# Moving router products between the halves of a projection, and turns ahead of scores

**Profile.** One profiled execution on the slowest core, in us unless ns is written; L12 is line 12 of the kernel. 1 busy time (PEld: TensorE's weight loads), 2 busy tenths in 40 slices (PEclk: granted clock), 3 DMA queues, 4 the chain that ended last, 5 costly groups with the idle time before them and its releaser, 6 DMA issues. The chain is left out here.

```text
span 1548.7 us, 21334 instructions
## 1 busy us (share of the span) xinstructions
PE 1276.4 (82%) x6616; PEld 953.2 (62%) x6616; DVE 927.0 (60%) x1322; ACT 749.8 (48%) x1241; POOL 361.5 (23%) x338
## 2 busy tenths in 40 slices
PE   7798799979999978788786699943799999999930
PEld 1576476856666656544444477732688888888830
DVE  0827875245555545687786445546553458789827
ACT  0435562145666655678878301103432347678622
POOL 0320402013000000246456522311011112112104
PEclk9899799979999999799999799865899999999975
DMA  8410111060000000052310232214553779899924
GB/s 347 135 55 28 56 47 62 24 208 15 8 8 10 1 8 9 6 174 70 110 62 1 87 125 86 78 54 193 229 184 94 232 242 337 324 345 396 326 45 199
DMA packets 68694, 194.34 MB, mean 125 GB/s; under 512 B 26352, under 2 KB 29424, under 8 KB 56464
## 3 DMA queue, kind: packets, MB, share of 16 engines
q1 hardware_dynamic: 62112, 169.77, 29.2%
q0 software_dynamic: 6512, 23.66, 6.4%
HBM read 163.05 MB, written 30.36 MB: 125 GB/s over the span
## 5 line engine op out<-in xcount | busy, mean ns | idle before, releaser
L983 DVE TENSOR_REDUCE NB<-ps 128x1 f32<-128x1280 f32 x128 | 190.7, 1490 | 83.8 <-PE ps L1105 60.6
L1124 PE MATMUL ps<-ident,EX 128*128 128x128 f32 x960 | 143.0, 282 | 26.6 <-ACT wt L901 9.4
L1564 DVE TENSOR_TENSOR wlo<-wraw,whi 128x1024 fp32r<-128x1024 f32 x112 | 133.4, 1225 | 22.6 <-ACT whi L1664 16.7
L1798 PE MATMUL ps<-whi,xTh 128*128 128x512 f32 x352 | 140.5, 399 | 4.8 <-DVE xTl L1728 4.8
L1124 PEld LDWEIGHTS ps<-ident,EX 128*128 128x128 f32 x960 | 110.5, 145 | 54.1 <-issue 35.9
L1664 ACT ACTIVATE whi<-wraw 128x1024 fp32r<-128x1024 f32 x112 | 118.0, 1061 | 42.8 <-PE ps L1798 30.2
L1798 PE MATMUL ps<-whi,xTl 128*128 128x512 f32 x352 | 138.3, 393 | 0.0
L1798 PE MATMUL ps<-wlo,xTh 128*128 128x512 f32 x352 | 138.3, 393 | 0.0
L885 ACT ACTIVATE EX<-ps,NB 128x1024 f32<-128x1024 f32 x96 | 107.1, 1115 | 1.1
L481 PE MATMUL ps<-whi,xhi 128*128 128x512 f32 (+1 forms) x224 | 91.2, 407 | 12.2 <-POOL wlo L244 12.2
L244 POOL TENSOR_TENSOR wlo<-wraw,whi 128x512 fp32r<-128x512 f32 x32 | 49.7, 1579 | 209.6 <-ACT whi L256 209.6
(11 more groups left out here) (280 smaller groups left out, 2869.6 us busy)
## 6 DMA issues: line engine op xcount, KB each, us to landing
wraw<-in_wexp SPq DMA_DIRECT2D x84, 1024.0 KB, 9.5
wraw<-in_w_in SPq DMA_DIRECT2D x32, 256.0 KB, 4.0
row_h<-in_ada_w SPq DMA_DIRECT2D x4, 2048.0 KB, 9.3
row_l<-in_ada_w SPq DMA_DIRECT2D x4, 2048.0 KB, 9.6
adar<-in_ada_w SPq DMA_DIRECT2D x2, 3072.0 KB, 18.2
xraw<-in_xT SPq DMA_DIRECT2D x4, 1280.0 KB, 21.1
row_l<-in_w_out SPq DMA_DIRECT2D x2, 2048.0 KB, 13.9
xt<-in_x SPq DMA_DIRECT2D x8, 512.0 KB, 3.5
```

The source lines that it names most:

```text
L983: dve.tensor_reduce(NB[:, t % 4:t % 4 + 1], flat[:, T:2 * T] if t % 2 else flat[:, 0:T], AX.X, ALU.max, negate=True).then_inc(a2["mx_d"], 1)
L1124: mm = pe.transpose(ps[:, bank(slot), b * 256 + a * P:b * 256 + (a + 1) * P], EX[:, (2 * n + a) % 4, kt * P:(kt + 1) * P], ident[:, :])
L1564: eng.tensor_tensor(wlo4[:, u, :], wraw4[:, u, :], whi4[:, u, :].bitcast(F32), ALU.subtract).then_inc(a4[name], 1)
L1798: mm = pe.matmul(dst, x, y[:, u, cols], start=first and j == 0, stop=last and j == 2)
```

**Timings so far.**

| what | value |
| --- | --- |
| time, median of 3 runs | 1551.96 us (1551.57 to 1554.47) |
| the profiled execution's own time | 1550.55 us |
| its span | 1548.7 us |
| PE busy | 1276.4 us, 82% |
| PE weight loads busy | 953.2 us, 62% |
| DVE busy | 927.0 us, 60% |
| ACT busy | 749.8 us, 48% |
| POOL busy | 361.5 us, 23% |

**Computes.**

```python
def gqa_attend(q, k, v):          # per block of 128 queries
    s = einsum('bkgqd,bksd->bkgqs', qblk, k) * dh ** -0.5
    p = softmax(s, axis=-1)
    return einsum('bkgqs,bksd->bkgqd', p, v)

def diff_attend(q, k, v, lam):
    s = einsum('bhmqd,bhmsd->bhmqs', qblk, k) * dq ** -0.5
    p = softmax(s, axis=-1)
    w = p[:, :, 0] - lam * p[:, :, 1]
    return einsum('bhqs,bhsd->bhqd', w, v)
...
y = concatenate([ya, yb, yc], axis=-1) @ w_out
x = layer_norm(alpha * x + g1 * y, ln1_g, ln1_b)
h = x * (1.0 + sc2) + sh2
probs = softmax(h @ router_w, axis=-1)
```

**Modification.** The router products of token tile t - 2 are issued between the two halves of the projection of tile t. The projection waits for the first read of its PSUM banks (`y_rd`) and not for the sum behind it (`y_ev`). In the last token tile DVE does the two operations that POOL did. In the attention stage PE does a turn ahead of the scores of the same step, and DVE its low part ahead of the maximum of the same step, in all heads. ACT's program stays as it was.

```diff
 # vector, attention
+                    for r in turns_at(n, j):
+                        turn_lo(r)
                     for t in ended_at(n, j):
                         maximum(t)
                     if j in (1, 3) and n + 1 >= DU and n + 1 < UNITS:
                         ratio(n + 1, j // 2)
-                    for r in turns_at(n, j):
-                        turn_lo(r)
...
 # tensor, attention
+                    for r in turns_at(n, j):
+                        turn(r)
                     for t, part in scores_at(n, j):
                         score(t, part)
-                    for r in turns_at(n, j):
-                        turn(r)
...
 # gpsimd, projection
-            for t in range(ST):
-                if t + 1 < ST:
-                    ya_part(t + 1)
+            for t in range(ST - 1):
+                ya_part(t + 1)
...
 # vector, projection
-                ch.link(dve.tensor_tensor(res, ps[:, 2:4, :], mrow[:, 0, :], ALU.mult))
+                dve.tensor_tensor(res, ps[:, 2:4, :], mrow[:, 0, :], ALU.mult).then_inc(a3["y_rd"], 1)
+                dve.wait_ge(a3["y_rd"], t + 1)
...
+            last = (ST - 1) % 2
+            dve.tensor_tensor(x1[:, last, :], x1[:, last, :], ln1[:, 1, :], ALU.add).then_inc(a3["x1_done"], 1)
+            dve.wait_ge(a3["x1_done"], ST)
+            dve.wait_ge(a3[f"h_out{last}"], 16 * (ST // 2 - 1))
+            dve.wait_ge(a3["ht_mm"], ST - 2)
+            dve.tensor_tensor(hh[:, last, :], x1[:, last, :], mrow[:, 2, :], ALU.mult).then_inc(a3["h_mul"], 1)
             shift_h(ST - 1)
...
 # tensor, projection
                 if t:
-                    pe.wait_ge(a3["y_ev"], t)
+                    pe.wait_ge(a3["y_rd"], t)
                 for b in range(2):
                     cols = slice(b * 512, (b + 1) * 512)
+                    if b == 1 and t >= 2:
+                        route(t - 2)
                     for k in range(KD):
...
                 project(t)
                 if t:
                     turn_h(t - 1)
-                    route(t - 1)
+            route(ST - 2)
             turn_h(ST - 1)
             route(ST - 1)
```

More of the change, by code:

```diff
@@ L1213, in build @@
         a3 = {n: sem(n) for n in (
-            "c3_in", "pad_out", "xt0", "xt1", "yt_mm", "yt_hi", "yt_lo", "ya_lo", "y_mm", "y_ev", "ln_sq", "ln_rt", "x1g", "x1_done",
+            "c3_in", "pad_out", "xt0", "xt1", "y_rd", "yt_mm", "yt_hi", "yt_lo", "ya_lo", "y_mm", "y_ev", "ln_sq", "ln_rt", "x1g", "x1_done",
             "h_mul", "h_done", "x1_out0", "x1_out1", "h_out0", "h_out1", "ht_mm", "ht_cp", "lg_mm", "sm_in",
@@ L1322, in _ @@
                     dve.wait_ge(a3["c3_in"], 16 * 7)
-                ch.link(dve.tensor_tensor(res[:, :].rearrange("p (a b) -> p a b", a=2), ps[:, 2:4, :],
-                                          mrow[:, 0, :].rearrange("p (a b) -> p a b", a=2), ALU.mult))
+                dve.tensor_tensor(res[:, :].rearrange("p (a b) -> p a b", a=2), ps[:, 2:4, :],
+                                  mrow[:, 0, :].rearrange("p (a b) -> p a b", a=2), ALU.mult).then_inc(a3["y_rd"], 1)
+                dve.wait_ge(a3["y_rd"], t + 1)
                 dve.wait_ge(a3[f"xt{t % 2}"], 16 * (t // 2 + 1))
```

**Outcome.** Run time went up by 0.7%.

The kernel with the change takes 1563.86 us (median of 6 runs, 1559.42 to 1567.30) against 1552.16 us before (6 runs, 1551.52 to 1557.21). The ratio is 1.007 with a 95% interval of 1.0048 to 1.0092: slower by 11.7 us (7.5 to 14.3). The profiled execution took 1563.15 us, its span is 1561.3 us (1548.7 before).

A forecast was written before the change was run, and what follows sets the result against it. Two stages with different limits, in attention the differential heads' DVE and ACT chain from tile to tile: +19 us there, -8 us projection, -3 us grouped-query heads make +8 us, 1560 us, 8 times in 10 between 1541 and 1578.

The forecast's parts named there:

- all three terms: Differential heads about +19 us, projection about -8 us, grouped-query heads -3 us; sum +8 us.
- the two large ones: The differential heads, about +19 us, and the projection, about -8 us.
- The chain in the differential heads: Differential heads: the maximum waits for the low part, behind ScalarE's high part and the big exponential, starting 1.5 us later.
- The net of 0.8 us for each of 24 turns: Differential heads: maximum 1.5 us later, up to 0.69 us given back; net 0.8 us each, about +19 us.
- Only the turns at steps with a finished tile were counted: Differential heads: eight of ten turns of each of three heads stand at such steps, 24 turns.
- TensorE's order was taken as a small gain: Differential heads: earlier transposes on PE take back only ACT's 0.24 us of waiting.
- The projection: Projection stage: the router's wait goes and the last tile gets shorter, about -8 us.
- The last tile: Projection: two POOL operations of 2.34 us become two DVE ones of 1.23 us, 2.2 us less.
- The wait for the router's input hT: Projection: router products no longer stand behind hT's copy at a token tile's end; 5.6 us in 5 tiles goes.
- the way to come out faster: Late maxima fall into differential units' slack, PE loses bank waits, perhaps some projection clock: about 1540 us; chance of faster 0.27.
- The grouped-query heads: Turns mostly at steps without a finished maximum; going ahead of the scores only frees their bank sooner: guessed -3 us.

**Why the prediction was right, and where it was wrong inside.**

The forecast was slower, 1560 us in a range of 1541 to 1578 us; measured were 1563.86 us, 11.7 us over before. The direction and the size came out, but all three terms were too small, and the errors of the two large ones (20 us too little loss, 14 us too little gain) mostly cancelled. That the sum came so near was luck.

**Main cause.** The kernel is slower because in the differential heads VectorE's low part of a turn now stands ahead of the maximum, and TensorE's turn ahead of the scores. With both orders put back in those heads alone the kernel took 1526.4 us, 27.5 us under before, where the full change is 11.7 us over it: 39.2 us. Against these stand 21.6 us from the projection (measured with the projection's change alone, 1530.7 us against 1552.3 us) and 5.9 us from the grouped-query heads (1526.4 against 1530.7 us, each to its own runs of the kernel before). The three are differences of the same medians, so that they add up to 11.7 us is no check, and each has an uncertainty of 3 to 5 us. The traces are the check: from the last grouped-query units to the end of attention it is 287.2 us with the change and 249.1 us with the old orders in the differential heads, 38.1 us; the projection stage is 19.4 us shorter; and the grouped-query units are 6.2 us shorter than with the old orders and the same projection (283.2 us for 289.4).

**The chain in the differential heads was forecast rightly.** The prediction said that the maximum would wait for the low part, this for ScalarE's high part, and this for the big exponential of the tile before. After the change one tile follows the other in 4.56 us (maxima at 745.43, 749.99 and 754.55 us), with exactly these operations in between, where it was 3.12 and 2.57 us before. Copying the high part ahead of the big exponential, and nothing else, brought the interval to 3.33 us and the kernel from 11.7 us over to 9.6 us under before. That is 21.3 us, more than half of the loss. The Trainium skill, page "TensorE: Matmul & The Clock Gate", section "Architectural detail: the array is 16× 32×32, not 1× 128×128", calls the queues of ScalarE and VectorE strict FIFOs; the trace agrees, no maximum passes a low part that waits.

**Its size was wrong: +19 us forecast, +39.2 us measured.** Three steps of this term failed.
- The net of 0.8 us for each of 24 turns was too small. The forecast had each maximum 1.5 us later and took off up to 0.69 us, which should come back where VectorE was late. In a stretch of one unit with three such turns only 0.97 us came back (3.86 to 2.89 us) against 1.44 + 1.99 us lost in the ring. In the ring the low part is still there, only ahead of the maximum, so nothing comes back.
- Only the turns at steps with a finished tile were counted. The low part was moved ahead of the ratio too, and at step 3 that made the scaling of the second map start 3.65 us after a unit's output for 1.59 us, part of 2.79 us lost up to the first maximum.
- TensorE's order was taken as a small gain. With VectorE's order put back, the kernel took 1551.9 us for 1530.7 with the projection's change alone, so TensorE's order by itself cost 21.2 us. In it a turn waits up to 2.0 us for the bank of the turn one step earlier, 20.6 us in all, and the score products, which need no such bank, stand behind it; the clock was lower as well, and its share is not known. VectorE's order alone cost 41.6 us, both together 33.3 us over all heads, so they don't add up.

**The projection: -8 us forecast, -19.4 us in the stage's trace (-21.6 us by the times).** The last tile was right: 2.2 us forecast, and 6.2 us became 3.8 us. The wait for the router's input hT was nearly right: the forecast had 5.6 us in 5 tiles, from a window that leaves out the first ones; over the whole stage it was 8.9 us in 8 tiles, and 2.2 us of it stayed. Missing was the clock, some 10.5 us. Behind the wait and the 16-column products between two projections the next eight or so products ran at 1.2 GHz, 0.43 us apart for 0.23. With the router products between the halves the granted clock stays at 1.00 for 0.90, and a tile takes 14.4 us for 17.2. With attention as before and only the router products put back, tiles were as long as before again, at 0.90, and the kernel took 1548.7 us instead of 1530.7. The slow products were in the trace of before, and they were counted for nothing in the forecast's sum; the clock was named only as a part of the way to come out faster.

**The grouped-query heads: -3 us guessed, -5.9 us measured**, and only with both orders together. The reason given was that the turns stand mostly at steps without a finished tile. But 4.3 of the 6.2 us that the trace shows are in the one head that has three of its eight turns at a step with a finished tile (three stretches from one unit's output to the next took 33.64 us for 37.98). TensorE's order alone made them longer (41.23 us), VectorE's alone a little shorter (37.05 us). Why both together gain there stays open.

Open too is how much of the 39.2 us comes from the clock in the differential heads. It fell with the change: 0.74 and 0.92 in the two stretches of 22.8 and 21.4 us, for 1.00 in both before. The ring of 4.56 us holds no TensorE instruction, so what it adds is the waits'; but with the high part early, the first stretch took 21.3 us at 0.76 and the second 18.5 us at 1.00, while before they were 17.3 and 16.1. No run changed the clock alone.

**What to carry to other kernels.**

Before an operation is moved ahead of another on its engine, follow what it waits for on the other engines, through their own program order: here an operation of 0.69 us drew a big exponential and a copy into the chain from tile to tile. Moving only the waiter is the danger; moving the producer too (the high part ahead of the big exponential) got 21.3 of 39.2 us back. The same move can be right in one phase and wrong in another: in the grouped-query heads it gained 5.9 us, so a change "in all heads" should be timed by phase. And small products that wait for their input between two long runs of products may be better put into the middle of a run: here their wait was then gone and the granted clock stayed at 1.00. When a wait is counted from a window, the window should hold the whole stage.

**What the runs showed of the hardware.**

- The clock's share of a short wait was larger than the wait: 1.1 us of waiting before sixteen products of 16 columns went with 1.6 us lost by slow products behind them, in each of six token tiles. The same sixteen products in the middle of a projection left the granted clock at 1.00.
- Two orders on two engines that share PSUM banks are not worth the sum of their parts: with VectorE's order alone or TensorE's alone the grouped-query units gained nothing (290.5 and 290.7 us for 289.4), with both 6.2 us.
- One program's attention does not take the same time in every profile: with the same orders the differential heads, up to the end of attention, took 242.9, 245.9, 249.1 and 249.2 us, at a granted clock of 0.95, 0.94, 0.92 and 0.92.
